# The front of a decoder layer: modulation summed on VectorE, the first eight tiles of z with k outermost, and a new order of weight loads

### Which function is being tuned?

```python
D_MODEL, SEQ = 1024, 256            # IN_WIDTH is 3840, 32 experts, top 4
c_act = jax.nn.silu(c)
mod = (c_act @ w_mod[l] + b_mod[l])[:, None, :]          # c: (1, 1024), w_mod: (1024, 6144)
shift1, scale1, gate1, shift2, scale2, gate2 = jnp.split(mod, 6, axis=-1)
h = rmsnorm(x, g_pre_mix[l]) * (1.0 + scale1) + shift1   # x: (1, 256, 1024)
z = h @ w_in[l] + b_in[l]                                # w_in: (1024, 3840)
q, k, v, u_sg, v_sg, g_att, g_sg = jnp.split(z, SPLIT_POINTS, axis=-1)
y_att = sliding_window_attention(q, k, v, attn_sinks[l])
y_sg = chunked_spatial_gating(jax.nn.gelu(u_sg), jax.nn.gelu(v_sg), ...)
merged = (jax.nn.sigmoid(g_att) * (y_att @ w_br_attn[l])
          + jax.nn.sigmoid(g_sg) * (y_sg @ w_br_sg[l]))
y = merged @ w_out[l] + b_out[l]
x = x + gate1 * rmsnorm(y, g_post_mix[l])
h = rmsnorm(x, g_pre_ffn[l]) * (1.0 + scale2) + shift2
y = moe_ffn(h, w_router[l], b_router[l], w_mlp1[l], b_mlp1[l], w_mlp2[l], b_mlp2[l])
x = x + gate2 * rmsnorm(y, g_post_ffn[l])
```

### Which lines change?

The six modulation products are summed over k by DVE, as scaled rows of w_mod added up per partition, and PE sums each result over the partitions with a matmul against ones. The two modulation pieces that h needs (shift1, scale1) are laid out in DRAM as four quarters of 256 columns of each, and loaded alternately with quarters (in k) of the first piece of w_in. The first eight tiles of z are computed with k outermost, in four PSUM banks, as each k of h becomes ready. x is no longer normalised on DVE ahead of its transposition: it is multiplied with a diagonal matrix of the reciprocal norms. h is formed on ACT alone. Biases, gains and the spatial matrix come packed (and w_in and w_mod laid out by partition) from the host, in fewer transfers. The late modulation pieces go through slot 0, and the other front pieces through slots 1 and 2. The constants of the diff: `NQ` is 4, `QW` 256, `KT` 8, `HALF` 512, `TT` 2.

```diff
+PIECE_TILES = [8, 14, 22, 28]
...
+        def quarter(q):
+            rows = W[:, 2 - q // 2].rearrange("p k n -> p (k n)")
+            return rows[:, (q % 2) * KT * HALF:(q % 2 + 1) * KT * HALF].rearrange(
+                "p (k n) -> p k n", k=KT)
+        IN_SLOT, LATE_SLOT, BR_SLOT, OUT_SLOT = [0, 2, 1, 2], 0, 1, 2
+        def in_piece(i):
+            a, b = KT * D * i, KT * min(D * (i + 1), IN_W)
+            n = (b - a) // KT
+            return (W[:, IN_SLOT[i], :, :].rearrange("p k n -> p (k n)")[:, 0:KT * n]
+                    .rearrange("p (k n) -> p k n", k=KT),
+                    w_in[:, a:b].rearrange("p (k n) -> p k n", k=KT))
...
-        piece_done = [(mod_full, 1), (mod_full, 2), (z_full, 11), (z_full, 17), (mod_full, 3),
-                      (z_full, 25), (mod_full, 4), (z_full, 31), (mod_full, 5), (mod_full, 6),
-                      (br_full, KT), (y_full, 2 * TT)]
...
-            for n in range(FRONT_PIECES):
...
+            for m in range(TT):
+                sp.dma_start(x_sb[:, m, :], x_dram[:, m, :]).then_inc(x_in[m], 16)
+            dst, src = in_piece(0)
+            for q in range(NQ):
+                for h in range(2):
+                    k = slice(4 * h, 4 * h + 4)
+                    sp.dma_start(quarter(q)[:, k], w_mod_early[q][:, k]).then_inc(mq_full[2 * q + h], 16)
+                k = slice(2 * q, 2 * q + 2)
+                sp.dma_start(dst[:, k], src[:, k]).then_inc(wk_full[q], 16)
+            def load_in(i, done):
+                dst, src = in_piece(i)
+                sp.dma_start(dst, src).then_inc(done, 16)
+            def load_late(i, h):
+                k = slice(4 * h, 4 * h + 4)
+                sp.dma_start(W[:, LATE_SLOT, k, :], w_mod_late[i][:, k, :]).then_inc(late_full[2 * i + h], 16)
+            sp.wait_ge(acc_ready, 2)
+            load_in(1, in_full[1])
+            sp.dma_start(row_a, t["row_a"].to_broadcast([P, R_END])).then_inc(row_in, 16)
+            sp.dma_start(wT, t["sg_w"]).then_inc(sgw_in, 16)
+            sp.wait_ge(acc_ready, 4)
+            load_in(2, in_full[2])
+            load_late_vectors()
+            sp.wait_ge(z_full, PIECE_TILES[0])
+            load_late(0, 0)
+            load_late(0, 1)
+            for h in range(2):
+                sp.wait_ge(late_acc, 1 + h)
+                load_late(1, h)
+            sp.wait_ge(z_full, PIECE_TILES[1])
+            load_in(3, in_full[3])
+            for h in range(2):
+                sp.wait_ge(late_acc, 3 + h)
+                load_late(2, h)
+            sp.wait_ge(z_full, PIECE_TILES[2])
+            sp.dma_start(W[:, BR_SLOT], w_br).then_inc(br_in, 16)
+            for h in range(2):
+                sp.wait_ge(late_acc, 5 + h)
+                load_late(3, h)
+            sp.wait_ge(z_full, PIECE_TILES[3])
+            sp.dma_start(W[:, OUT_SLOT], w_out).then_inc(out_in, 16)
...
             act.wait_ge(xnT_full, 1)
-            act.wait_ge(mod_ready, 2)
-            for k in (2, 3, 6, 7):
-                s.activation(hT[:, k, :], bigf[:, k * SEQ:(k + 1) * SEQ], ACT.Identity,
-                             bias=modT[:, k:k + 1], scale=A1[:, k:k + 1]).then_inc(hT_act, 1)
-            for half in range(2):
-                act.wait_ge(z_full, 2 + half)
-                s.copy(wT[:, 4 * half:4 * half + 4, :],
-                       banks[:, 1 + half, :].rearrange("p (g t) -> p g t", g=4)
-                       ).then_inc(z_evac, 1)
+            s.copy(hT[:, 6:8, :].rearrange("p k s -> p (k s)"),
+                   bigf[:, 6 * SEQ:8 * SEQ]).then_inc(raw_copied, 1)
+            act.wait_ge(raw_copied, 1)
+            for k in range(KT):
+                act.wait_ge(mod_ready, k // 2 + 1)
+                src = bigf[:, k * SEQ:(k + 1) * SEQ] if k < 6 else hT[:, k, :]
+                s.activation(hT[:, k, :], src, ACT.Identity, bias=modT[:, 0, k:k + 1],
+                             scale=A1[:, k:k + 1]).then_inc(hT_act, 1)
...
+            for m in range(TT):
+                v.tensor_scalar(diag[:, m, :], ident[:], rstd[:, m:m + 1], None,
+                                ALU.mult).then_inc(diag_ready, 1)
+            def accumulate(acc, w, ks, fulls, done):
+                for k in ks:
+                    if k % 4 == 0:
+                        dve.wait_ge(fulls[k // 4], 16)
+                    if k == 0:
+                        ins = v.tensor_scalar(acc, w[:, k, :], cact[:, k:k + 1], None, ALU.mult)
+                    else:
+                        ins = v.scalar_tensor_tensor(out=acc, in0=w[:, k, :], scalar=cact[:, k:k + 1],
+                                                     in1=acc, op0=ALU.mult, op1=ALU.add)
+                    link(ins)
+                dve.sem_inc(done, 1)
+            dve.wait_ge(cact_ready, 1)
+            for q in range(NQ):
+                two = slice(2 * q, 2 * q + 2)
+                accumulate(acc_early[:, q, :], quarter(q), range(KT), mq_full[2 * q:2 * q + 2], acc_ready)
+                dve.wait_ge(mod_full, q + 1)
+                link(v.tensor_tensor(modT[:, :, two], mod_cols[:, :, two],
+                                     vecs[:, V_MOD:V_COLS].rearrange("p (i k) -> p i k", i=2)[:, :, two],
+                                     ALU.add))
+                v.scalar_tensor_tensor(out=A1[:, two], in0=modT[:, 1, two], scalar=1.0,
+                                       in1=vecs[:, V_GPREMIX + 2 * q:V_GPREMIX + 2 * q + 2],
+                                       op0=ALU.add, op1=ALU.mult).then_inc(mod_ready, 1)
+            def late_modulation(i, h):
+                accumulate(h2[:, i % 2, :], W[:, LATE_SLOT], range(4 * h, 4 * h + 4),
+                           late_full[2 * i:2 * i + 2], late_acc)
...
+            for h in range(2):
+                late_modulation(0, h)
             logits(1, L0, bigf[:, 0:1024].rearrange("p (h k) -> p h k", h=HEADS), dist[:, P:2 * P])
...
+            for h in range(2):
+                late_modulation(1, h)
+            dve.wait_ge(mod_full, NQ + 1)
+            for h in range(2):
+                late_modulation(2, h)
+            dve.wait_ge(late_in, 16 * 4)
+            dve.wait_ge(mod_full, NQ + 2)
             link(v.tensor_tensor(mod_late[:, 0, :], mod_late[:, 0, :], mod_ps, ALU.add))
             dve.sem_inc(mod_evac, 1)
-            v.tensor_tensor(mod_late[:, 0, 0:QW], mod_late[:, 0, 0:QW], post_rows[:, 0, 0:QW],
+            v.tensor_tensor(mod_late[:, 0, 0:QW], mod_late[:, 0, 0:QW], g_post_mix,
                             ALU.mult).then_inc(mod_rows_ready, 1)
+            for h in range(2):
+                late_modulation(3, h)
...
-            def modulation(i, n):
-                w = piece_in(n)
-                at = (i % 2) * QW
-                for k in range(KT):
-                    if k == 4 and n in MOD_EARLY:
-                        pe.wait_ge(mod_rest_full[n], 16)
-                    for q in range(NQ):
-                        last = mm(mod_ps[q * QUARTER:(q + 1) * QUARTER, at:at + QW],
-                                  cact[:, k:k + 1].to_broadcast([P, QUARTER]),
-                                  w[:, k, q * QW:(q + 1) * QW], start=(k == 0),
-                                  stop=(k == KT - 1))
-                last.then_inc(mod_full, 1)
-            pe.wait_ge(cact_ready, 1)
-            modulation(0, MOD_EARLY[0])
-            pe.wait_ge(xn_ready, TT)
+            pe.wait_ge(diag_ready, TT)
             for k in range(KT):
                 for m in range(TT):
-                    last = tr(bigf[:, k * SEQ + m * P:k * SEQ + (m + 1) * P],
-                              xn[:, m, k * P:(k + 1) * P], ident[:])
+                    last = mm(bigf[:, k * SEQ + m * P:k * SEQ + (m + 1) * P],
+                              x_sb[:, m, k * P:(k + 1) * P], diag[:, m, :], start=True, stop=True)
             last.then_inc(xnT_full, 1)
-            modulation(1, MOD_EARLY[1])
-            pe.wait_ge(mod_evac, 1)
-            for j in range(4):
-                last = tr(mod_ps[:, j * P:(j + 1) * P], mod_early[:, j * P:(j + 1) * P], ident[:])
-            last.then_inc(modT_full, 1)
-            pe.wait_ge(sgw_in, 16)
-            for half in range(2):
-                for g in range(4):
-                    last = tr(banks[:, 1 + half, g * P:(g + 1) * P],
-                              sg_rows[:, 4 * half + g, :], ident[:])
-                last.then_inc(z_full, 1)
+            def mod_columns(q):
+                pe.wait_ge(acc_ready, q + 1)
+                if q:
+                    pe.wait_ge(mod_ready, q)
+                for i in range(2):
+                    for j in range(2):
+                        last = mm(mod_cols[:, i, 2 * q + j:2 * q + j + 1],
+                                  acc_early[:, q, i * QW + j * P:i * QW + (j + 1) * P], ones[:, 0:1],
+                                  start=True, stop=True)
+                last.then_inc(mod_full, 1)
+            pe.wait_ge(raw_copied, 1)
+            mod_columns(0)
+            w = in_piece(0)[0]
```

(143 more changed lines are left out.)

214 lines of the change are left out of this document (71 added, 143 removed).

### What does the profiler show before the change?

One profiled execution on the slowest core, in us unless ns is written; L12 is line 12 of the kernel. 1 busy time (PEld: TensorE's weight loads), 2 busy tenths in 40 slices (PEclk: granted clock), 3 DMA queues, 4 the chain that ended last, 5 costly groups with the idle time before them and its releaser, 6 DMA issues.

```text
span 1178.7 us, 31584 instructions
## 1 busy us (share of the span) xinstructions
PE 970.1 (82%) x13385; PEld 593.8 (50%) x13386; DVE 157.3 (13%) x356; ACT 166.9 (14%) x433; POOL 98.1 (8%) x311
## 2 busy tenths in 40 slices
PE   3799999969797869665969699998789978789984
PEld 1577877455453535332535355554445544445542
DVE  0024013361010101000101011111011101011102
ACT  2115120221010101000101011111111111011101
POOL 0000000010010101000101011110101110001100
PEclk9999999959988989878989899999999989899998
DMA  8977585689999999999999996999999999999996
GB/s 310 391 260 283 210 349 205 283 352 410 428 429 429 433 430 431 430 430 432 430 431 429 430 433 285 427 427 437 433 429 427 427 437 433 429 427 427 439 430 269
DMA packets 38414, 461.46 MB, mean 391 GB/s; under 512 B 4141, under 2 KB 6998, under 8 KB 21750
## 3 DMA queue, kind: packets, MB, share of 16 engines
q1 hardware_dynamic: 35564, 457.84, 92.3%
q10 hardware_dynamic: 2826, 3.27, 0.8%
HBM read 458.48 MB, written 2.62 MB: 391 GB/s over the span
## 4 chain that ended last, share of the span: by engine, by line
PE 54%; DMA 38%; ACT 2%; issue 2%; another core or an unknown queue 1%; DVE 1%; SPq 1%; ACTq 0%; POOL 0%; POOLq 0%; DVEq 0%
DMA weight_slots<-w_mlp 33%; PE banks L1320 28%; PE banks L1099 7%; DMA weight_slots<-parked 3%; PE banks L1290 3%; DMA weight_slots<-w_in 3%; PE banks L1311 2%; PE banks L1298 2%; PE banks L1218 2%; PE banks L1230 2%; PE banks L1062 1%; PE banks L1138 1%; PE banks L1305 1%; ACT work_sb L718 1%
## 5 line engine op out<-in xcount | busy, mean ns | idle before, releaser
L1320 PE MATMUL banks<-weight_slots,work_sb 128*32 128x256 f32 x9408 | 577.5, 394 | 77.1 <-DMA weight_slots<-w_mlp 50.0
L1320 PEld LDWEIGHTS banks<-weight_slots,work_sb 128*32 128x32 f32 x9408 | 311.8, 114 | 304.8 <-DMA weight_slots<-w_mlp 58.6
L1311 PE MATMUL banks<-b1q,bsel 128*32 128x256 f32 x784 | 67.8, 420 | 79.8 <-DMA weight_slots<-w_mlp 72.7
L1006 DVE TENSOR_SCALAR work_sb<-banks 128x256 f32<-128x256 f32 x49 | 20.8, 425 | 701.1 <-PE banks L1320 701.1
L488 POOL TENSOR_TENSOR gsel<-sel,gates 128x128 f32<-128x128 f32 x98 | 37.2, 400 | 731.9 <-PE banks L1353 731.6
L1099 PE MATMUL banks<-weight_slots 128*128 128x256 f32 x400 | 87.7, 380 | 2.2 <-DMA weight_slots<-w_in 2.2
L710 ACT ACTIVATE work_sb<-work_sb 128x256 f32<-128x256 f32 x49 | 20.4, 416 | 466.3 <-DVE work_sb L1006 466.3
L1099 PEld LDWEIGHTS banks<-weight_slots 128*128 128x128 f32 x400 | 75.6, 190 | 14.1 <-DMA weight_slots<-w_in 2.5
L1311 PEld LDWEIGHTS banks<-b1q,bsel 128*32 128x32 f32 x784 | 23.8, 117 | 108.1 <-DMA weight_slots<-w_mlp 79.0
L1290 PE MATMUL banks<-h,sel 128*32 128x256 f32 x800 | 57.3, 406 | 2.6 <-POOL sel L482 2.6
L1298 PE MATMUL banks<-work_sb,gm 32*128 32x256 f32 x800 | 57.3, 400 | 0.6 <-ACT work_sb L721 0.6
(11 more groups left out here) (189 smaller groups left out, 478.1 us busy)
## 6 DMA issues: line engine op xcount, KB each, us to landing
weight_slots<-w_mlp SPq DMA_DIRECT2D x64, 4096.0 KB, 36.3
weight_slots<-w_mlp SPq DMA_DIRECT2D x64, 2048.0 KB, 39.5
weight_slots<-w_mod SPq DMA_DIRECT2D x4, 4096.0 KB, 17.3
weight_slots<-w_mod SPq DMA_DIRECT2D x4, 2048.0 KB, 19.7
weight_slots<-w_in SPq DMA_DIRECT2D x2, 4096.0 KB, 22.4
weight_slots<-w_in SPq DMA_DIRECT2D x2, 2048.0 KB, 32.1
weight_slots<-w_out SPq DMA_DIRECT2D x1, 4096.0 KB, 21.1
weight_slots<-w_in SPq DMA_DIRECT2D x1, 3072.0 KB, 17.0
```

Source lines behind the costliest of these rows:

```text
L1006: v.tensor_scalar(gbuf, bank_g, LIMIT, None, ALU.min).then_inc(g_ready, 1)
L1311: mm(bank[part[q], :], bsel[:, bias_row + q // 2, :], b1q[:, (q % 2) * QW:(q % 2 + 1) * QW], start=True, stop=False)
L1320: last = mm(bank[part[q], :], turned[:, at:at + BLK], w[:, k % 4, c:c + QW], start=(begins and k == 0), stop=(k == KT - 1))
```

### How long did it take before?

| what | value |
|---|---|
| median of 3 runs | 1182.5 us (1182.46 to 1183.32) |
| the profiled execution, its own time | 1180.41 us |
| its span in the profile | 1178.7 us |
| its mean granted TensorE clock | 0.937 of full speed |
| busy share of the span | PE 82%, PEld 50%, DVE 13%, ACT 14%, POOL 8% |
| DMA over the span | 461.46 MB, mean 391 GB/s |
| DMA by slices of 29.5 us, slices 1 to 9 | 310 391 260 283 210 349 205 283 352 GB/s |
| DMA by slices, slices 10 to 39 | mostly 427 to 439 GB/s |
| chain that ended last, by engine | PE 54%, DMA 38% |

### What happened to the run time?

Run time went down by 0.91%.

The changed kernel takes 1171.2 us (median of 4 runs, 1170.5 to 1174.0) against 1182.5 us before. The ratio is 0.9909, with a 95% interval of 0.9891 to 0.9926: faster by 0.9%, 11.3 us, where 33 us were forecast.

The account below looks back on a forecast made before the run. PE was taken to bound the front, an unbroken chain from 42.6 to 233 us, and DMA the experts behind it. 21 + 12.5 - 1.5 = 32 us, rounded up to 33: 1182.5 - 33 = 1149.5 us, range 1141 to 1160.

Parts of the forecast that it names:

- The early stage: First eight tiles of z, run with k outermost while weights arrive, end at 49 to 50 us, 21 us sooner.
- The late modulation on PE: Four products of 3.59 us leave PE, four sums over partitions of about 0.45 us come in: 12.5 us saved.
- The stalls: Late modulation: the last of DVE's sums is needed about when ready, so 1 to 2 us are taken off.
- all the front's loads: Loads up to the end of w_out: some 65 MB, 155 us at 420 GB/s, under PE's 198 us.
- The rest: Experts behind the front run at the DMA rate, 420 GB/s, unchanged, so the front's gain should reach the end.
- worst case: One late slot: DVE's last three sums each 12 us late, no early gain, about 1190 us; chance of slower 0.02.

### Why was the prediction right in direction and wrong in size?

The prediction was 1149.5 us, with a range of 1141 to 1160 us; the kernel takes 1171.2 us.

*The early stage: the size right, the path only in part.* The forecast was that the first eight tiles of z, run with k outermost while the weights arrive, end at 49 to 50 us and not at 70.6 us: the last loads land at 38 us, and DVE and PE finish behind them. The tiles end at 49.3 us, and the second scores, the last work but three tiles ahead of the trouble, start at 79.0 us and not at 100.3 us: 21.3 us sooner, as forecast. The last of these loads lands at 37.6 us. But neither DVE's early sums nor PE wait for a load between 9 and 49 us: PE works almost without a break from 18.7 us on, and the stage ends when PE's own work does. So the end hangs on PE's clock, which the forecast left out. In the traces of three variants of the changed kernel, altered only behind this stage, the granted clock fell to 0.50 or 0.60 from 20 to 24 us, and the stage ended at 52.2 to 53.2 us. That it ended at 49.3 us in this one was partly luck.

*The late modulation on PE: right.* Four products of the conditioning vector with w_mod, of 3.59 us each, were to go from PE, and four sums over partitions of 0.45 us to come. The sums take 0.57 us each, which makes 12.1 us saved. DVE's additions over 1024 columns were put at 1.3 us each and take 1.285 us.

*The stalls: the step that failed.* The prediction said that the last of DVE's sums is needed about when it is ready, and took off 1 to 2 us for stalls. It looked at the last sum; the first one did the harm. PE stood still for 16.8 us, from 90.75 to 107.6 us, the main cause of the missing gain. The chain was this. The first late piece of w_mod, in two halves whose issues began at 57.8 and 58.3 us, landed at about 87 and 92 us. DVE had its sum in program order ahead of the second attention logits, whose scores were there by about 80 us, and started them at 97.6 us. ACT stood idle for 15.88 us until then: it had the exps of these logits, and a root that waits for DVE's layer norm, ahead of the next gate tiles, and emptied no bank until 107.1 us. PE, with three banks filled, waited.

*Why the load was late.* The prediction compared all the front's loads, 65 MB, with the DMA rate over the whole front, and found some 43 us of slack. The average had it; the one load that the order of DVE now waits for had not. Ahead of it in SP's queue stood 0.9 MB of packed rows, broadcast in one transfer as 4 rows to 32 partitions each. With these rows laid out whole in DRAM, and nothing else changed, the piece was issued at the same time (57.5 us), but the sum started at 74.0 us and not at 87.3 us, PE's wait fell from 16.8 to 3.6 us, and the kernel took 1156.7 us, inside the predicted range. Four transfers of one row to 32 partitions did nearly the same (1158.3 us), and so did issuing all the late vectors behind the piece (1159.0 us). So 12 to 15 of the lost microseconds hung on that transfer's form and place.

The Trainium skill, "DMA: Bandwidth & Descriptors", section "Rules for kernel authors", says that an access pattern whose outermost dimension has a size c under 16 keeps the whole transfer on at most c engines. By that rule the 4 by 32 broadcast runs on at most four, and a broadcast of one row to 32 partitions can run on all sixteen. The times agree with it (1171.2 us with the one, 1158.3 us with the other), and so does the DMA share of 0.21 from 84 to 92 us; no trace counts the engines of one transfer. The kernel before spread its vectors in the same 4 by 32 form, but there PE waited for no load from 42.6 us to the end of w_out.

*The order on DVE counts too, but isn't the cheaper cure.* With the first late sum moved behind the layer norm and the softmax, PE's stop at 90.8 us went, but the kernel took 1174.3 us, no less than the 1171.2 us: the sum holds the only slot for late pieces, and its lateness came back as 9.9 us of waits for this sum and two later ones, and 2.7 us for w_in. With the late modulation put back on PE it took 1180.2 us. In these two traces 3.7 and 3.9 us were lost to a lower clock ahead of the edit, so the first of them shows no loss of its own, and the sums on DVE are worth some 5 to 9 us as the loads now stand.

The Trainium skill, "PSUM — Partial Sum Buffer", section "Engine vs sequencer instructions", says that the queues of ScalarE and VectorE are strictly first in, first out. The timelines agree: DVE sat idle for 13.15 us ahead of a sum while it had the second logits' inputs for the last 7 us of them.

*Three smaller terms.* Behind the stop, PE ran at a granted clock of 0.80 for 13.2 us: the eight tiles that stand around it, from 80.1 us to 128.4 us, took 30.9 us of work where they took 27.8 us before, 3.1 us. The fourth late product had covered DVE's two steps on the spatial gate; with a sum of 0.57 us in its place PE stands still for 2.05 us, from 160.3 us on. And the first 32 instructions of the branch product behind that take 8.79 us, at a clock of 0.83 over the stretch, and not 7.11 us. The sum is 21.3 + 12.1 - 16.8 - 3.1 - 2.05 - 1.7 = 9.75 us, against 9.6 us measured at the end of w_out and 10.0 us in the span. With the rows laid out whole the same sum is 21.3 + 12.1 - 3.6 - 2.2 - 2.05 - 1.7 = 23.85 us (the eight tiles take 30.0 us of work there), against 23.8 us measured at the end of w_out. So even then stalls and the clock behind them cost 9.5 us, where the prediction took off 1.5 us: the term was too small with or without the broadcast.

*The rest is as forecast:* what the front gained at the end of w_out reached the end of the kernel.

One sum of the prediction doesn't come out, though nothing hung on it. Its worst case, three waits of 12 us and no gain in the early stage, was put at about 1190 us; with the 12.5 us saved on PE these terms give 1182.5 + 36 - 12.5 = 1206 us.

### What carries over to other kernels?

When work moves to an engine that is idle on average, find what stands behind it in that engine's order and who waits for that: an idle engine that must wait for a load passes the load's lateness on. Time such a load by what is queued ahead of it, transfer by transfer, and not by bytes over the average rate; a small broadcast of 4 by 32 can hold up megabytes. A slot that only the slowed consumer gives back turns a later sum into later loads, so reordering alone may bring the cost back. And compare traces ahead of the edit first: here 3 to 4 us between two traces arose where the kernels didn't differ.

### What did the runs show of the hardware?

One 0.9 MB broadcast in the form 4 by 32 cost the transfers behind it at least 13 us. From 84 to 92 us the DMA share was 0.21 at 88 GB/s, and 1.04 at 425 GB/s with the plain load. From 60 to 70 us the share was 1.06 at 221 GB/s, and 1.03 at 340 GB/s with the plain load. One issue in SP's queue of late vectors took 11.45 us, but with the plain load another one took 9.54 us, so long issues aren't a mark of the broadcast. TensorE's granted clock averaged 0.65 over the 16.85 us in which PE did nothing, and 0.80 over the next 13.2 us; of its two levels, 1.2 and 2.4 GHz, it held the lower while PE stood still, from 96 to 108 us, where the records show 0.50. From 20 to 24 us, when PE had worked since 10.3 us with two waits of 0.7 and 1.2 us, the granted clock was 1.00 in three traces and 0.50 to 0.60 in three others of kernels that are the same up to there.
